# The opening of a hybrid encoder layer: first weight chunk in two depth halves, constants behind the second token tile

## The chip, the cores and the metric

The kernel runs on one core of a Trainium2 chip. The time is in device microseconds, the median of several executions. One core has TensorE (PE, with its own weight-load row PEld), VectorE (DVE), ScalarE (ACT), GpSimd (POOL), SyncE (SP), and 16 DMA engines that serve all queues. In this kernel only SP and POOL issue DMAs.

## The reference, cut to what matters

One encoder layer over two sequences, 1024 tokens (sample) and 512 tokens (prompt), of width 1024:

```
h    = RMSNorm(x) * norm1_g
proj = h @ w_in                    # q, k, v, z, xbc, dt_raw
att  = differential_attention(rope(q), rope(k), v, lam)      # 4 heads
lam  = exp(sum(lq0*lq1)) - exp(sum(lq2*lq3)) + 0.2           # from params
ssm  = bidirectional_ssd(z, silu(conv(xbc)), dt_raw, a_log)  # 8 heads
x    = x + concat(att, ssm) @ w_out
x    = x + expert_choice_SwiGLU_MoE(RMSNorm(x))              # 16 experts
y    = RMSNorm(x)
```

All is float32. Of both operands of the input projection the kernel makes a rounded high part and the rest, a low part, and TensorE accumulates hi*hi + hi*lo + lo*hi: three matmuls for each.

## The kernel before

Tokens go in 12 tiles of 128 (tiles 0 to 7 the sample, 8 to 11 the prompt), in three blocks of four tiles. The input projection of a block runs over 12 weight chunks of 1 MB (2048 float32 per partition: 8 depth slices of 256 columns); two column tiles `m` of 128 columns come from each chunk. There is no planner: each engine has its order written out by hand, and semaphores tie them.

What happens to a chunk `g`: SP loads it (`load`, L479; from chunk 2 on it waits until the low part of chunk g-2 is made), ScalarE copies it to a rounded high part `whi` (`split`, L834), and VectorE subtracts to get the low part `wlo` (`split`, L1288, which is line L1291 in the profile) and raises `w_lo_done`.

What happens to a token tile `t`: POOL loads it to `xin` (`load_tile`, L584; two buffers, so tile 2 waits until tile 0 is transposed). ScalarE squares and sums it and takes a square root (`rms`, L841: L844 and L847), VectorE makes the mean (L1300), the reciprocal (L1302) and the product with the gain (L1305) (`normed`). TensorE transposes it in two groups of four (`turn_tokens`, L2029; line L2039), ScalarE takes the high part out (`tokens_hi`, L854), VectorE the low part (`tokens_lo`, L1313). `ht_lo_done` counts those.

The opening, engine by engine. SP: constants `cst` (448 KB: identity, cumulative masks, rotation), parameters `par` (236.5 KB), then a wait until token tile 1 has landed (L499), then chunks 0 and 1, and the dt weights. POOL: tile 0, tile 1, gain; then tiles 2 and 3 as their buffers come free, and the rope tables. ScalarE: a first copy, two Exp (L883, L884), `rms(0)`, `rms(1)`, `tokens_hi(0)`, `split(0)`, `tokens_hi(1)`, `rms(2)`, `rms(3)`, then in the block `tokens_hi(2)`, `tokens_hi(3)`, `split(1)`. VectorE: the lambda constants (L1350 to L1360), `normed(0)`, `normed(1)`, `tokens_lo(0)`, `split(0)`, `tokens_lo(1)`, `normed(2)`, `normed(3)`; in the block `tokens_lo(2)`, `tokens_lo(3)`, `selectors` (L1371 to L1377), three memsets, the sine table's sign (L1396), `split(1)`. TensorE (L2066 to L2092): transposes of tiles 0 and 1, a wait for the low part of chunk 0 and of both tiles, column tile 0 over the first 256 tokens (`early`, 24 matmuls), transposes of tiles 2 and 3, column tile 1 over the first 256 tokens, a wait for the low parts of all four tiles, then both column tiles over the last 256 tokens (`late`), and column tile 2 onwards over all 512 tokens; column tile 2 needs `w_lo_done` of chunk 1 (L2111).

Semaphores raised once per sequence carry some square roots later in the program (`osum_done`, `orms_done`, `nms_done`, `nrms_done`, `sums_out`, `rt_a`).

Of the kernel before, what the change touches and what calls it, by code (L numbers as in the profile page):

```python
# [11 lines left out]
ALU = mybir.AluOpType  # L12
# [65 lines left out]
def hybrid_encoder(nc, x, w_in, w_out, w_moe, params, consts, rope, gains, y):  # L78
# [7 lines left out]
    def sem(name):  # L86
        return ctx.enter_context(nc.semaphore(name))

    with ctx:
# [185 lines left out]
        osum_done, orms_done, on_done, ot_done, ot_out = (sem("osum_done"), sem("orms_done"), sem("on_done"),  # L275
                                                          sem("ot_done"), sem("ot_out"))
# [10 lines left out]
        sq_done, nsum_done, nms_done, nrms_done = (sem("sq_done"), sem("nsum_done"), sem("nms_done"),  # L287
                                                   sem("nrms_done"))
        sums_out, sums_turned = sem("sums_out"), sem("sums_turned")
# [9 lines left out]
        rt_v, rt_a, rt_p = sem("rt_v"), sem("rt_a"), sem("rt_p")  # L299
        own_dve, own_act, own_pool = sem("own_dve"), sem("own_act"), sem("own_pool")  # L300

# [172 lines left out]
        def _(sp):  # L474
            sp.dma_start(cst[:, :], consts).then_inc(fixed_in, 16)
            sp.dma_start(par[:, :], params).then_inc(fixed_in, 16)

# [103 lines left out]
        def _(pool):  # L581
# [247 lines left out]
        def _(act):  # L829
# [63 lines left out]
            for s, (t0, nt, blocks, cap) in enumerate(SEQS):  # L893
# [130 lines left out]
                act.wait_ge(osum_done, s + 1)  # L1024
                act.activation(asum[:, 2, 0:4 * nt], asum[:, 1, 0:4 * nt], ACT.Sqrt).then_inc(orms_done, 1)
# [99 lines left out]
                act.activation(sums[0:64 * nh, :], pb[6][0:64 * nh, :], ACT.Copy).then_inc(sums_out, 1)  # L1125
                act.wait_ge(nms_done, s + 1)
                act.activation(dts[:, 1, 0:2 * nt], dts[:, 0, 0:2 * nt], ACT.Sqrt).then_inc(nrms_done, 1)
# [35 lines left out]
                act.activation(aff[:, 0:nt // 2], aff[:, 0:nt // 2], ACT.Exp).then_inc(rt_a, 1)  # L1163
# [120 lines left out]
        def _(dve):  # L1284
# [39 lines left out]
            def chosen(s):  # L1324
# [19 lines left out]
                else:  # L1344
# [3 lines left out]
            dve.wait_ge(fixed_in, 32)  # L1348
            lam4 = p_("lam").rearrange("p (i j) -> p i j", i=4)
            own.link(tt(conv_acc[0][:, 0:64], lam4[:, 0, :], lam4[:, 1, :], ALU.mult))  # L1350
            own.link(tt(conv_acc[0][:, 64:128], lam4[:, 2, :], lam4[:, 3, :], ALU.mult))
            own.link(dve.tensor_reduce(lamt[:, 0:2], conv_acc[0][:, 0:128].rearrange("p (i j) -> p i j", i=2), AX.X,
                                       ALU.add))

            own.link(ts(lamt[:, 8:9], p_("sub_g"), 1.0 - LAM_INIT, None, ALU.mult))
            own.link(dve.tensor_reduce(lamt[:, 10:11], c("rot"), AX.X, ALU.add))
            dve.wait_ge(own_act, 3)
            own.link(tt(lamt[:, 4:5], lamt[:, 2:3], lamt[:, 3:4], ALU.subtract))
            own.link(ts(lamt[:, 6:7], lamt[:, 4:5], LAM_INIT, -1.0, ALU.add, ALU.mult))
            own.link(ts(stat[:, 1, :], stat[:, 0, :], -1.0, None, ALU.mult))  # L1360
# [6 lines left out]
            normed(3)  # L1367

# [10 lines left out]
            for s, (t0, nt, blocks, cap) in enumerate(SEQS):  # L1379
# [216 lines left out]
                ts(asum[:, 1, 0:4 * nt], asum[:, 0, 0:4 * nt], 1.0 / P, EPS, ALU.mult, ALU.add).then_inc(osum_done, 1)  # L1596
                dve.wait_ge(orms_done, s + 1)
# [133 lines left out]
                ins.then_inc(nms_done, 1)  # L1731
                dve.wait_ge(nrms_done, s + 1)
# [77 lines left out]
                dve.wait_ge(rt_a, s + 1)  # L1810
# [208 lines left out]
        def _(pe):  # L2019
            mm = pe.matmul  # L2020
            pe.wait_ge(fixed_in, 32)
# [35 lines left out]
            for s, (t0, nt, blocks, cap) in enumerate(SEQS):  # L2057
                ph = 7 * s
                L = nt * P
                for b in blocks:  # L2060
# [8 lines left out]
                    pe.wait_ge(w_lo_done, FIRST_CHUNK[b] + 1)  # L2069
# [504 lines left out]
```

## Time and profile before

| | |
|---|---|
| time, median of 3 runs | 1957.43 us (1954.93 to 1963.57) |
| the profiled execution's own time | 1958.37 us |
| its span, first to last instruction | 1956.6 us |
| mean granted TensorE clock | 0.977 |
| TensorE busy | 1840.7 us, 94% |
| VectorE, ScalarE, GpSimd busy | 75%, 54%, 16% |
| DMA | 325.14 MB, mean 166 GB/s |

Times in a timeline are counted from the span's start, which is the first instruction of any engine. The brackets behind a row tell how long the engine had been idle and what released it. The chain of waits is followed back from the last instruction: it names at each moment the one thing that the end hung on.

### The profile page before, as it was taken

How to read it: one execution, taken by the hardware profiler on the slowest of the kernel's cores; microseconds unless marked ns; L12 is line 12 of the kernel's file. 1: busy time of each engine (PE TensorE's matmuls, PEld its weight loads, DVE VectorE, ACT ScalarE, POOL GpSimd, SP SyncE). 2: the span in 40 equal slices, each digit the busy share in tenths (PEclk: the TensorE clock that was granted, in tenths of full speed). 3: DMA queues.
4: the chain of work that ended last, by engine and by line, in shares of the span. 5: the costliest groups of instructions: out<-in, count | busy, mean ns of one | idle time of the engine just before them, and what ended most of it. 6: DMA issues, size and time to landing. Idle time of an engine off the chain costs nothing.

```text
span 1956.6 us, 31540 instructions
## 1 busy us (share of the span) xinstructions
PE 1840.7 (94%) x11490; PEld 1640.9 (84%) x11490; DVE 1463.4 (75%) x2276; ACT 1062.9 (54%) x1536; POOL 315.3 (16%) x333
## 2 busy tenths in 40 slices
PE   6999998998899999978969999999999999999995
PEld 6888876887679978756868999999999999999994
DVE  4445777998876688787677777778787777878786
ACT  4324337896751533387435565555556555565574
POOL 1000002221950100034210111001121110011110
PEclk9999999999999999988978999999999999999998
DMA  6333230000132523200346777777777777777886
GB/s 209 103 107 131 80 119 11 1 1 1 34 139 79 216 76 105 89 12 17 124 183 226 260 253 245 229 258 246 261 268 254 252 234 240 260 258 247 311 273 238
DMA packets 62756, 325.14 MB, mean 166 GB/s; under 512 B 8336, under 2 KB 14608, under 8 KB 32464
## 3 DMA queue, kind: packets, MB, share of 16 engines
q1 hardware_dynamic: 46640, 265.55, 37.9%
q0 software_dynamic: 16032, 58.47, 10.1%
q8 instruction: 53, 0.87, 0.2%
q14 instruction: 31, 0.25, 0.0%
HBM read 287.55 MB, written 34.87 MB: 165 GB/s over the span
## 4 chain that ended last, share of the span: by engine, by line
PE 80%; DVE 10%; ACT 5%; issue 3%; POOL 1%; DMA 1%; SPq 0%; POOLq 0%; DVEq 0%; ACTq 0%
PE psum L2457 21%; PE psum L2025 10%; PE psum L2027 10%; PE psum L2026 10%; PE psum L2458 9%; PE psum L2480 3%; PE psum L2479 3%; PE psum L2176 3%; PE psum L2155 2%; PE psum L2164 1%; PE psum L2156 1%; DVE wlo L1291 1%; DVE conv_acc L1458 1%; ACT prob L996 1%; PE psum L2253 1%
## 5 line engine op out<-in xcount | busy, mean ns | idle before, releaser
L2457 PE MATMUL psum<-xT,whi 128*128 128x384 f32 x1024 | 295.7, 361 | 1.2 <-DVE xT L2002 1.2
L2457 PE MATMUL psum<-xT,whi_x 128*128 128x384 f32 x1024 | 293.7, 359 | 0.0
L1931 DVE TENSOR_TENSOR wlo_x<-wraw_x,whi_x 128x2048 fp32r<-128x2048 f32 x96 | 218.3, 2286 | 58.9 <-ACT whi_x L1229 58.9
L2458 PE MATMUL psum<-xT,wlo 128*128 128x192 f32 x1024 | 257.3, 251 | 0.0
L2458 PE MATMUL psum<-xT,wlo_x 128*128 128x192 f32 x1024 | 256.4, 250 | 0.0
L2025 PE MATMUL psum<-ht_hi,whi 128*128 128x512 f32 (+1 forms) x624 | 237.7, 381 | 11.9 <-DVE ht_lo L1313 6.5
L2027 PE MATMUL psum<-ht_hi,wlo 128*128 128x512 f32 (+1 forms) x624 | 235.0, 377 | 0.0
L2026 PE MATMUL psum<-ht_lo,whi 128*128 128x512 f32 (+1 forms) x624 | 234.9, 376 | 0.0
L1931 DVE TENSOR_TENSOR wlo<-wraw,whi 128x2048 fp32r<-128x2048 f32 x94 | 213.4, 2282 | 16.2 <-ACT whi L1229 16.1
L2458 PEld LDWEIGHTS psum<-xT,wlo 128*128 128x128 f32 x1024 | 196.9, 192 | 0.6
L2458 PEld LDWEIGHTS psum<-xT,wlo_x 128*128 128x128 f32 x1024 | 195.6, 191 | 0.0
L2457 PEld LDWEIGHTS psum<-xT,whi 128*128 128x128 f32 x1024 | 193.6, 189 | 2.2 <-issue 1.6
L2457 PEld LDWEIGHTS psum<-xT,whi_x 128*128 128x128 f32 x1024 | 192.2, 188 | 0.0
L1229 ACT ACTIVATE whi_x<-wraw_x 128x2048 fp32r<-128x2048 f32 x96 | 179.8, 1905 | 1.6 <-DMA wraw_x<-moe_chunks 1.6
L1229 ACT ACTIVATE whi<-wraw 128x2048 fp32r<-128x2048 f32 x94 | 177.7, 1910 | 2.6 <-DMA wraw<-moe_chunks 2.6
L2025 PEld LDWEIGHTS psum<-ht_hi,whi 128*128 128x128 f32 x624 | 119.5, 192 | 35.6 <-DVE wlo L1291 7.7
L2027 PEld LDWEIGHTS psum<-ht_hi,wlo 128*128 128x128 f32 x624 | 119.3, 191 | 21.2
L2026 PEld LDWEIGHTS psum<-ht_lo,whi 128*128 128x128 f32 x624 | 119.5, 192 | 20.1
L1291 DVE TENSOR_TENSOR wlo<-wraw,whi 128x2048 fp32r<-128x2048 f32 x46 | 105.2, 2287 | 40.2 <-ACT whi L838 40.0
L1241 ACT ACTIVATE hid<-hm 128x192 fp32r<-128x192 f32 x128 | 40.6, 364 | 166.3 <-DVE hm L1946 166.3
L838 ACT ACTIVATE whi<-wraw 128x2048 fp32r<-128x2048 f32 x46 | 87.8, 1909 | 62.4 <-PE psum L2027 62.4
L2025 PE MATMUL psum<-whi,mix_hi 128*128 128x256 f32 x384 | 110.8, 289 | 3.9 <-DVE x L1744 2.3
(382 smaller groups left out, 4077.6 us busy)
## 6 DMA issues: line engine op xcount, KB each, us to landing
wraw<-moe_chunks SPq DMA_DIRECT2D x96, 1024.0 KB, 5.9
wraw_x<-moe_chunks SPq DMA_DIRECT2D x96, 1024.0 KB, 6.7
wraw<-w_in_chunks SPq DMA_DIRECT2D x36, 1024.0 KB, 4.9
wraw<-w_out_chunks SPq DMA_DIRECT2D x8, 1024.0 KB, 5.3
xin<-x POOLq DMA_DIRECT2D x12, 512.0 KB, 5.4
acc_scratch<-x POOLq DMA_DIRECT2D x12, 512.0 KB, 3.3
h_scratch<-h POOLq DMA_DIRECT2D x12, 512.0 KB, 4.0
fin<-acc_scratch SPq DMA_DIRECT2D x11, 512.0 KB, 10.9
```

What stands on the lines that cost most here:

```text
L838: act.activation(whi[:, g % 2, :, :], wraw[:, g % 2, :].rearrange("p (k n) -> p k n", k=KT), ACT.Copy).then_inc(w_hi_done, 1)
L1229: act.activation(moe_hi[i % 4], moe_raw[i % 4].rearrange("p (k n) -> p k n", k=KT), ACT.Copy).then_inc(w_hi_done, 1)
L1291: tt(wlo[:, g % 2, :, :], wraw[:, g % 2, :].rearrange("p (k n) -> p k n", k=KT), whi[:, g % 2, :, :].bitcast(F32), ALU.subtract).then_inc( ...
L1931: tt(moe_lo[i % 4], moe_raw[i % 4].rearrange("p (k n) -> p k n", k=KT), moe_hi[i % 4].bitcast(F32), ALU.subtract).then_inc(w_lo_done, 1)
L2025: mm(out, wh, xh, start=first, stop=False, **kw)
L2026: mm(out, wh, xl, start=False, stop=False, **kw)
L2027: return mm(out, wl, xh, start=False, stop=final, **kw)
L2176: last = mm(pb[6 + (w // 4) % 2][:, (w % 4) * P:(w % 4 + 1) * P], wgtT[:, w % 2, kk * P:(kk + 1) * P], v[:, kk, h * P:(h + 1) * P], start= ...
L2457: mm(bank[:, 0:2 * TOK], hi[:, k, cols], xT[:, k, :], start=(k == 0), stop=False)
L2458: last = mm(bank[:, 0:TOK], lo[:, k, cols], xT[:, k, 0:TOK], start=False, stop=(k == KT - 1))
L2479: mm(bank_p, hid[:, k, P:256], hi[:, :, k, :], start=(k == 0), stop=False)
L2480: last = mm(bank_p, hid[:, k, P:256], lo[:, :, k, :], start=False, stop=(k == KT - 1))
```

## The change

- SP asks for the identity alone (64 KB, with a semaphore of its own, `ident_in`), then for chunk 0 in two depth halves of 512 KB, before it waits for token tile 1. The other constants and the parameters come behind that wait, ahead of chunk 1.
- POOL asks for the gain ahead of token tile 1.
- ScalarE and VectorE split chunk 0 in two halves each, put between the steps of the first two token tiles. ScalarE loads the square root's table ahead of the first token tile.
- The lambda constants (VectorE) and the two Exp (ScalarE) move behind the low and high parts of token tile 3.
- TensorE begins column tile 0 with its first four depth slices once the first half is split, goes on with the other four once the second is, then runs column tile 1 early, and only then transposes tiles 2 and 3.
- Semaphores `osum_done`/`nms_done` become one, `means_ready`, and `orms_done`/`sums_out`/`nrms_done`/`rt_a` one, `roots_ready`, with counts to match.

The diff, cut to the opening; the renamed semaphores are left out:

```diff
         def _(sp):
-            sp.dma_start(cst[:, :], consts).then_inc(fixed_in, 16)
-            sp.dma_start(par[:, :], params).then_inc(fixed_in, 16)
+            sp.dma_start(ident, consts[:, 0:P]).then_inc(ident_in, 16)
+            sp.dma_start(wraw[:, 0, 0:KT * CW // 2], w_in[0][:, 0:KT * CW // 2]).then_inc(half_in, 16)
+            sp.dma_start(wraw[:, 0, KT * CW // 2:], w_in[0][:, KT * CW // 2:]).then_inc(raw_in[0], 16)
...
-                        load(FIRST_CHUNK[b] + j, w_in[j])
+                        if b == 0 and j == 0:
+                            sp.dma_start(cst[:, P:NCST], consts[:, P:NCST]).then_inc(fixed_in, 16)
+                            sp.dma_start(par[:, :], params).then_inc(fixed_in, 16)
+                        else:
+                            load(FIRST_CHUNK[b] + j, w_in[j])
...
             load_tile(0)
+            pool.dma_start(gain[:, :], gains[0]).then_inc(gain_in, 16)
             load_tile(1)
-            pool.dma_start(gain[:, :], gains[0]).then_inc(gain_in, 16)
...
-            act.wait_ge(fixed_in, 32)
+            act.wait_ge(ident_in, 16)
             own.link(act.activation(mark2[0:1, 0:1], ident[0:1, 0:1], ACT.Copy))
-            act.wait_ge(own_dve, 5)
-            act.activation(lamt[:, 2:4], lamt[:, 0:2], ACT.Exp).then_inc(own_act, 1)
-            act.activation(stat[:, 0, :], p_("a_log"), ACT.Exp).then_inc(own_act, 1)
-            own.n = 3
+            use_table(ACT.Sqrt)
+
+            def first_split(ks):
+                return act.activation(whi[:, 0, ks, :], wraw[:, 0, :].rearrange("p (k n) -> p k n", k=KT)[:, ks, :],
+                                      ACT.Copy)
             rms(0)
+            act.wait_ge(half_in, 16)
+            own.step(first_split(slice(0, KT // 2)))
             rms(1)
+            act.wait_ge(raw_in[0], 16)
+            first_split(slice(KT // 2, KT)).then_inc(w_hi_done, 1)
             tokens_hi(0)
-            split(0)
             tokens_hi(1)
...
                     if b == 0:
                         tokens_hi(2)
                         tokens_hi(3)
+                        act.wait_ge(fixed_in, 32)
+                        act.wait_ge(own_dve, 9)
+                        act.activation(lamt[:, 2:4], lamt[:, 0:2], ACT.Exp).then_inc(own_act, 1)
+                        act.activation(stat[:, 0, :], p_("a_log"), ACT.Exp).then_inc(own_act, 1)
+                        own.n = 4
...
             normed(0)
+            dve.wait_ge(own_act, 2)
+            own.step(first_split(slice(0, KT // 2)))
             normed(1)
             tokens_lo(0)
-            split(0)
+            dve.wait_ge(w_hi_done, 1)
+            first_split(slice(KT // 2, KT)).then_inc(w_lo_done, 1)
             tokens_lo(1)
             normed(2)
             normed(3)
+            def lambdas():
+                dve.wait_ge(fixed_in, 32)
+                own.step(tt(conv_acc[0][:, 0:64], lam4[:, 0, :], lam4[:, 1, :], ALU.mult))
+                own.link(tt(conv_acc[0][:, 64:128], lam4[:, 2, :], lam4[:, 3, :], ALU.mult))
...
+                dve.wait_ge(own_act, 4)
+                own.wait()
+                own.link(tt(lamt[:, 4:5], lamt[:, 2:3], lamt[:, 3:4], ALU.subtract))
...
...
                     if b == 0:
+                        lambdas()
                         selectors()
...
-            pe.wait_ge(fixed_in, 32)
+            pe.wait_ge(ident_in, 16)
...
-                    pe.wait_ge(w_lo_done, FIRST_CHUNK[b] + 1)
+                    if b:
+                        pe.wait_ge(w_lo_done, FIRST_CHUNK[b] + 1)
...
                     else:
+                        pe.wait_ge(own_dve, 3)
                         pe.wait_ge(ht_lo_done, 4)
-                        column_tile(0, early)
+                        column_tile(0, early, first)
+                        pe.wait_ge(w_lo_done, 1)
+                        column_tile(0, early, second)
+                        column_tile(1, early)
                         turn_tokens(2)
                         turn_tokens(3)
-                        column_tile(1, early)
                     pe.wait_ge(ht_lo_done, 2 * TPB * (b + 1))
+                    pe.wait_ge(fixed_in, 32)
```

## Rows read from the trace of the kernel before

**Rows 1.** The page, parts 1 and 2: busy time by engine, granted clock by slice.

```profile
PE 1840.7 (94%) x11490; PEld 1640.9 (84%) x11490; DVE 1463.4 (75%) x2276; ACT 1062.9 (54%) x1536; POOL 315.3 (16%) x333
...
PEclk9999999999999999988978999999999999999998
```

**Rows 2.** Windows: from:to, length, busy us (count) of PE PEld DVE ACT POOL, PEclk, DMA.

```profile
19.60:23.40 3.80, 3.78 (x18) 3.80 (x19) 3.05 (x5) 1.52 (x4) 0.00 (x0) 1.00 0.97 322
...
90.00:110.00 20.00, 20.00 (x90) 16.55 (x89) 11.95 (x14) 6.01 (x6) 0.00 (x0) 1.00 0.33 111
```

**Rows 3.** Chain of waits, first 36 us: start us, us, what held it.

```profile
1.31 5.92 DMA xin<-x
...
8.41 1.28 ACT L847
...
22.52 0.21 PE psum L2025
...
27.90 0.12 PE psum L2027
```

**Rows 4.** Timeline of the opening: start us, us, engine, line, operation [idle before].

```profile
8.49 0.91 SPq L482 DMA_DIRECT2D wraw<-w_in_chunks  x2
...
10.14 1.28 DVE L1305 SCALAR_TENSOR_TENSOR xin<-xin,small,gain 128x1024 f32<-128x1024 f32 x1
...
11.52 0.20 ACT L847 ACTIVATE small<-small 128x1 f32<-128x1 f32 x1 [0.57 <-DVE small L1300]
...
11.57 3.69 PE L2039 MATMUL psum<-cst,xin 128*128 128x128 f32 x16 [11.57 <-DVE xin L1305]
...
12.70 0.60 ACT L854 ACTIVATE ht_hi<-psum 128x512 fp32r<-128x512 f32 x1 [0.97 <-PE psum L2039]
...
14.04 1.91 ACT L838 ACTIVATE whi<-wraw 128x2048 fp32r<-128x2048 f32 x1
...
15.98 2.29 DVE L1291 TENSOR_TENSOR wlo<-wraw,whi 128x2048 fp32r<-128x2048 f32 x1 [1.11 <-ACT whi L838]
...
18.19 1.28 DVE L1313 TENSOR_TENSOR ht_lo<-psum,ht_hi 128x512 fp32r<-128x512 f32 x2
...
19.62 0.55 PE L2025 MATMUL psum<-ht_hi,whi 128*128 128x256 f32 x1 [4.35 <-DVE ht_lo L1313]
```

**Rows 5.** DMA queue 0 from 3.5 to 4.0 us, then issues of 0 to 8 us.

```profile
q0 software_dynamic: 6, 0.02, 15.7%
...
xin<-x POOLq DMA_DIRECT2D x2, 512.0 KB, 6.2
...
gain<-gains POOLq DMA_DIRECT2D x1, 512.0 KB, 7.1
```

**Rows 6.** Timeline, from the second transposes to the use of chunk 1.

```profile
24.32 1.91 PE L2039 MATMUL psum<-cst,xin 128*128 128x128 f32 x16
...
25.58 2.48 DVE L1313 TENSOR_TENSOR ht_lo<-psum,ht_hi 128x512 fp32r<-128x512 f32 x4 [2.21 <-ACT ht_hi L854]
...
28.93 0.28 PE L2025 MATMUL psum<-ht_hi,whi 128*128 128x256 f32 x1
...
30.93 2.29 DVE L1291 TENSOR_TENSOR wlo<-wraw,whi 128x2048 fp32r<-128x2048 f32 x1
...
34.70 0.40 PE L2025 MATMUL psum<-ht_hi,whi 128*128 128x512 f32 x1
```

**Rows 7.** Timeline, first and last VectorE instruction of the lambda constants.

```profile
4.75 0.23 DVE L1350 TENSOR_TENSOR conv_acc<-par 128x64 f32<-128x64 f32 x1 [3.85 <-DMA par<-params]
...
6.63 0.17 DVE L1360 TENSOR_SCALAR stat<-stat 128x16 f32<-128x16 f32 x1
```

**Rows 8.** Timeline around the tiles 4 and 5: ScalarE, VectorE, TensorE.

```profile
60.34 0.20 ACT L847 ACTIVATE small<-small 128x1 f32<-128x1 f32 x1 [0.22 <-DVE small L1300]
...
63.79 2.29 DVE L1291 TENSOR_TENSOR wlo<-wraw,whi 128x2048 fp32r<-128x2048 f32 x1
...
67.36 0.39 PE L2025 MATMUL psum<-ht_hi,whi 128*128 128x512 f32 x1
```

More of the change, by code:

```diff
@@ L286, in hybrid_encoder @@
         z_used = sem("z_used")
-        sq_done, nsum_done, nms_done, nrms_done = (sem("sq_done"), sem("nsum_done"), sem("nms_done"),
-                                                   sem("nrms_done"))
-        sums_out, sums_turned = sem("sums_out"), sem("sums_turned")
+        sq_done, nsum_done = sem("sq_done"), sem("nsum_done")
+        roots_ready, means_ready = sem("roots_ready"), sem("means_ready")
+        sums_turned = sem("sums_turned")
         mix_hi_done, mix_lo_v, mix_lo_p = sem("mix_hi_done"), sem("mix_lo_v"), sem("mix_lo_p")
@@ L298, in hybrid_encoder @@
         lg_done = sem("lg_done")
-        rt_v, rt_a, rt_p = sem("rt_v"), sem("rt_a"), sem("rt_p")
+        rt_v, rt_p = sem("rt_v"), sem("rt_p")
         own_dve, own_act, own_pool = sem("own_dve"), sem("own_act"), sem("own_pool")
+        ident_in = sem("ident_in")
+        half_in = sem("half_in")
         idx_ready, cur_ready = sem("idx_ready"), sem("cur_ready")
@@ L1022, in _ @@
                 squares(act, s, nt - 1)
-                act.wait_ge(osum_done, s + 1)
-                act.activation(asum[:, 2, 0:4 * nt], asum[:, 1, 0:4 * nt], ACT.Sqrt).then_inc(orms_done, 1)
+                act.wait_ge(means_ready, 2 * s + 1)
+                act.activation(asum[:, 2, 0:4 * nt], asum[:, 1, 0:4 * nt], ACT.Sqrt).then_inc(roots_ready, 1)
                 use_table(ACT.Exp)
@@ L1124, in _ @@
                 act.wait_ge(nsum_done, s + 1)
-                act.activation(sums[0:64 * nh, :], pb[6][0:64 * nh, :], ACT.Copy).then_inc(sums_out, 1)
-                act.wait_ge(nms_done, s + 1)
-                act.activation(dts[:, 1, 0:2 * nt], dts[:, 0, 0:2 * nt], ACT.Sqrt).then_inc(nrms_done, 1)
+                act.activation(sums[0:64 * nh, :], pb[6][0:64 * nh, :], ACT.Copy).then_inc(roots_ready, 1)
+                act.wait_ge(means_ready, 2 * s + 2)
+                act.activation(dts[:, 1, 0:2 * nt], dts[:, 0, 0:2 * nt], ACT.Sqrt).then_inc(roots_ready, 1)
                 for jo in range(4):
@@ L1162, in _ @@
                 act.wait_ge(rt_v, 2 * s + 1)
-                act.activation(aff[:, 0:nt // 2], aff[:, 0:nt // 2], ACT.Exp).then_inc(rt_a, 1)
+                act.activation(aff[:, 0:nt // 2], aff[:, 0:nt // 2], ACT.Exp).then_inc(roots_ready, 1)
                 if s == 0:
@@ L1347, in _, with first_split @@
             own.link(dve.memset(mark[0:1, :], 0.0))
[L1348 to L1360, printed above, removed]
+            def first_split(ks):
+                return tt(wlo[:, 0, ks, :], wraw[:, 0, :].rearrange("p (k n) -> p k n", k=KT)[:, ks, :],
+                          whi[:, 0, ks, :].bitcast(F32), ALU.subtract)
             normed(0)
+            dve.wait_ge(own_act, 2)
+            own.step(first_split(slice(0, KT // 2)))
             normed(1)
             tokens_lo(0)
-            split(0)
+            dve.wait_ge(w_hi_done, 1)
+            first_split(slice(KT // 2, KT)).then_inc(w_lo_done, 1)
             tokens_lo(1)
@@ L1367, in _ @@
             normed(3)
+            def lambdas():
+                dve.wait_ge(fixed_in, 32)
+                lam4 = p_("lam").rearrange("p (i j) -> p i j", i=4)
+                own.step(tt(conv_acc[0][:, 0:64], lam4[:, 0, :], lam4[:, 1, :], ALU.mult))
+                own.link(tt(conv_acc[0][:, 64:128], lam4[:, 2, :], lam4[:, 3, :], ALU.mult))
+                own.step(dve.tensor_reduce(lamt[:, 0:2], conv_acc[0][:, 0:128].rearrange("p (i j) -> p i j", i=2),
+                                           AX.X, ALU.add))
+                own.step(ts(lamt[:, 8:9], p_("sub_g"), 1.0 - LAM_INIT, None, ALU.mult))
+                own.step(dve.tensor_reduce(lamt[:, 10:11], c("rot"), AX.X, ALU.add))
+                dve.wait_ge(own_act, 4)
+                own.wait()
+                own.link(tt(lamt[:, 4:5], lamt[:, 2:3], lamt[:, 3:4], ALU.subtract))
+                own.link(ts(lamt[:, 6:7], lamt[:, 4:5], LAM_INIT, -1.0, ALU.add, ALU.mult))
+                own.link(ts(stat[:, 1, :], stat[:, 0, :], -1.0, None, ALU.mult))
             def selectors():
@@ L1595, in _ @@
                 dve.wait_ge(o_summed, t0 + nt)
-                ts(asum[:, 1, 0:4 * nt], asum[:, 0, 0:4 * nt], 1.0 / P, EPS, ALU.mult, ALU.add).then_inc(osum_done, 1)
-                dve.wait_ge(orms_done, s + 1)
+                ts(asum[:, 1, 0:4 * nt], asum[:, 0, 0:4 * nt], 1.0 / P, EPS, ALU.mult, ALU.add).then_inc(means_ready, 1)
+                dve.wait_ge(roots_ready, 4 * s + 1)
                 own.link(dve.reciprocal(asum[:, 3, 0:4 * nt], asum[:, 2, 0:4 * nt]))
@@ L1730, in _ @@
                              turned_sums[:, g * nh:(g + 1) * nh, :, 0], 1.0 / 256, EPS, ALU.mult, ALU.add)
-                ins.then_inc(nms_done, 1)
-                dve.wait_ge(nrms_done, s + 1)
+                ins.then_inc(means_ready, 1)
+                dve.wait_ge(roots_ready, 4 * s + 3)
                 own.link(dve.reciprocal(dts[:, 2, 0:2 * nt], dts[:, 1, 0:2 * nt]))
@@ L1809, in _ @@
                 tt(af, lg, per_token(0).to_broadcast([P, 2, half, NE]), ALU.subtract).then_inc(rt_v, 1)
-                dve.wait_ge(rt_a, s + 1)
+                dve.wait_ge(roots_ready, 4 * s + 4)
                 own.link(dve.tensor_reduce(per_token(16), af, AX.X, ALU.add))
@@ L2354, in project @@
                     if u == 0:
-                        pe.wait_ge(sums_out, s + 1)
+                        pe.wait_ge(roots_ready, 4 * s + 2)
                         for j in range(TPB):
```

3 lines of the change are left out of this document (1 added, 2 removed).

## The prediction, made before the changed kernel ran

> **What bounds the kernel now.** I read the page first, for the share of each engine: TensorE is busy 94% of the span, and its clock is granted in full for most slices [rows 1]. Windows of the projection's steady part then show no idle TensorE at all: 20.00 of 20 us [rows 2]. So whatever reaches TensorE later or sooner at the start is carried on through the projection one for one. The opening is the one stretch the change touches, and I read it by the chain of waits and then by the timeline. The chain begins with the load of token tile 0, 1.31 us for 5.92 us, goes through ScalarE's table load at 8.41 [rows 3], the normalised tile at 10.14, the transposes at 11.57, the split of chunk 0 (ScalarE 14.04, VectorE 15.98 to 18.27), the low parts of tile 1 (to 19.47), and only at 19.62 does the first projection matmul run [rows 4]. From there on TensorE is not idle: column 0 early, transposes from 24.32, column 1 early, the late halves from 28.93, column 2 at 34.70 [rows 6].
>
> Two margins matter. The last low part of tiles 2 and 3 is made at 25.58 + 2.48 = 28.06, hidden behind column 1 early, which ends at 28.93. And chunk 1 is split at 30.93 + 2.29 = 33.22, 1.48 us ahead of its use at 34.70 [rows 6].
>
> **The start of the projection.** The table load leaves the chain. Before, tile 0 landed at 7.23 (1.31 + 5.92 [rows 3]); square and read of the sum end at 8.40, the load runs 8.41 to 9.69, and the product starts at 10.14, so 0.45 after the load. Tile 1 shows the same steps without a load: its mean starts 0.18 before the root at 11.52 [rows 4], so with the table there tile 0's root could begin at 8.67 and the product at 9.11. That saves 1.03 us. After landing X0 the product starts at X0 + 1.88 and, 1.28 + 0.15 later (as 10.14 to 11.57), the transposes at X0 + 3.31.
>
> Now the rest, from X0. ScalarE's root ends at X0 + 1.64. The first half of chunk 0 has 1024 elements a partition; by half of 1.91 [rows 4] and some 0.1 fixed I take 1.05, so it ends at X0 + 2.7. Square and sum of tile 1 take 1.15 more, to X0 + 3.85. VectorE finishes tile 0's product at X0 + 3.16, then the first half's low part: between 0.64 (one of the two 512-wide in 1.28) and 2.29 for 2048 [rows 4] lies 1.2, to X0 + 4.38. Mean, root and reciprocal of tile 1 add 0.55, its product 1.28: X0 + 6.22; transposes from X0 + 6.37. Behind it VectorE does in order: two low parts of tile 0 (to X0 + 7.6), the second half of chunk 0 (1.2, to X0 + 8.8), and two of tile 1. Their high parts are there by X0 + 7.5 + 0.6 and + 0.85 more, by the distance 11.57 to 12.70 and ScalarE's pace, so VectorE is the limit: X0 + 10.0, and TensorE starts 0.15 later, at X0 + 10.15. Before, it was 19.62 - 7.23 = 12.39 after landing. The new order is thus worth 2.24 us if X0 stays. The first-half start is worth nothing: the low parts of tile 1 are the last of its three conditions by over a microsecond.
>
> **X0 does not stay.** SP now asks for 64 + 1024 KB ahead of its wait, in place of 684.5 KB. POOL's queue moved nothing until just before 4.0 us [rows 5], when SP's 684.5 KB were nearly through. Some 400 KB more of SP's now lie in the first microseconds of tile 0's load. At the 322 KB per us of a window with a DMA share of 0.97 [rows 2] they cost at most 1.2 us, and at least nothing, if they fit into gaps of POOL's queue. I take 0.7, a little over the middle: X0 = 7.93. Tile 1 is now third in POOL's queue and lands where the gain did, 2.58 + 7.1 = 9.7 (the issue starts 1.28 after 1.31) [rows 5], plus 0.7: 10.4. ScalarE wants it at X0 + 2.7 = 10.63. It is just in time. The start is then 18.08 in place of 19.62: 1.54 earlier. Bounds: 1.0 to 2.2 earlier.
>
> A rule that bears on it, from the Trainium skill, "DMA: Bandwidth & Descriptors", section on queues and arbitration: each DMA engine takes turns between the queues that have work. By it SP's extra bytes would all be served turn by turn with tile 0, and the delay would be the 1.2 rather than the 0.7. The rows only show that the two queues hardly met before.
>
> **The transposes of tiles 2 and 3, moved behind column 1.** This is the step that costs. Before, from start to the late halves: 28.93 - 19.62 = 9.31 us, no idle time. After: column 0 early 4.70 (19.62 to 24.32, its first 18 matmuls at 0.21 us each, the 1.2 GHz level, although the granted clock is written as 1.00 there [rows 2, 3]), column 1 early 24 x 0.12 = 2.88, then the transposes, and from their start to the last low part 28.06 - 24.32 = 3.74, and 0.15: 11.47. The column that covered the way through ScalarE and VectorE now stands ahead of it. TensorE idles some 2 us, and the step costs 2.16. If the clock came up at once, 18 x 0.09 = 1.6 are saved; if it stayed at the lower level through all 48, 30 x 0.09 = 2.7 are lost.
>
> **Chunk 1 is late.** VectorE used to go from the last low part (28.06) to the split (30.93) in 2.87 us, with the selectors, memsets and the sine table. Now the lambda constants are in between: 6.63 + 0.17 - 4.75 = 2.05 before [rows 7], of which some 0.15 are waits the change removes: 1.9 (bounds 1.5 and 3.2, the latter with a table load of 1.28 in the way). The Exp needs its own table again; ScalarE can load it between its last high part, a microsecond before VectorE's last low part, and VectorE's sums, so it is hidden. Behind ScalarE's wait stands the high part of chunk 1; it ends 3.2 after the last low part, VectorE wants it at 4.8. Chunk 1 is ready for TensorE at 1.9 + 2.87 + 2.29 + 0.15 = 7.2 after the last low part. TensorE wants it 0.15 + (34.70 - 28.93) = 5.92 after. It waits 1.3 us, where it had 1.5 to spare.
>
> **Sum.** -1.54 + 2.16 + 1.29 = +1.9 us. Column 2 starts near 36.6. SP's later loads hang on splits that keep their distance to TensorE, which is the bound again, so it stays. The square root's table must come back for tile 4: before, the root ran at 60.34 with none; a load of 1.28 behind the sum's end delays it by 1.08, and chunk 4's low part from 63.79 + 2.29 = 66.08 to 67.16, before its use at 67.36 [rows 8]. Hidden by 0.2 us. The merged semaphores count the same events in the same order, at the same waits: nothing. The bounds together: -2.2 + 2.16 - 1.6 + 0.9 = -0.8, and -1.0 + 2.16 + 2.7 + 2.6 = +6.5.
>
> The profiled execution took 1958.37 (1.8 around its span), so it would be 1960.3; it lies 0.94 above the median, and against that the forecast is 1959.3.
>
> **Rivals.** (a) Faster: the clock is up when column 0 starts, and the loads do not disturb each other. The transposes of tile 1 now end some 2 us before the column, not 4.3, which speaks for it; that it was at the lower level 4.3 us after 16 transposes speaks against. Then -2.2 - 1.6 + 2.16 + 0.9 = -0.8: 1956.6. It decides from the last low part of tile 3 at 27.5 or sooner; then chunk 1 is there at 34.70. (b) The token tiles land later than by 0.7: tile 1 behind 1 MB of weights at over 12 us. For it: its place as last of 2.6 MB; against: POOL's queue moves 4 KB packets at full rate once alone. 1.5 us more: 1960.8. (c) A change of table costs more than its load. In the trace it does not: the load ends at 9.69 and the product follows 0.45 later, the same steps as at tile 1. The cost would be another 1.4 each at the Exp (0.7 of it seen) and at tile 4 (2.46 in place of 1.08, so 1.2 of waiting on chunk 4): 1961.2. The Trainium skill, "ScalarE: Activation LUTs", what a table load costs, says this: 1.28 us and as much again of drain, and that functions of one set should be batched, which the moved Exp breaks. The trace shows the first number and not the second. (d) The change does its work in the opening, and the stretches with a lowered clock later (slices 19 to 23 [rows 1]) fall differently; the three runs before span 8.6 us. Anything from 1955 to 1964.
>
> **Chances.** Forecast 0.60, (a) 0.12, (b) 0.15, (c) 0.06, (d) 0.07. The cases all lie between 1956 and 1962, and the runs' own scatter is about -2.5 and +6 around the median, so the range is 1954.5 to 1964.5. This kernel tells a difference from none at about 0.5%, 9.8 us. Nothing in the opening reaches that: what lies before the first projection matmul is 19.6 us in all. Only (d) in its ends can. Faster 0.03, same 0.93, slower 0.04.
>
> **What would show it.** In the changed trace: no table load between tile 0's sum and root; tile 0 landing near 7.9; the first projection matmul near 18.1 with the wait on tile 1's low part and not on chunk 0; an idle stretch of about 2 us on TensorE behind the transposes of tiles 2 and 3; column 2 at about 36.6 after a wait for chunk 1; no wait for chunk 4. If column 2 starts at 34.7 or before, the prediction's sign is wrong; if the first matmul is later than 19, the DMA term is.

## The result, and the profile after

The changed kernel takes 1963.56 us (median of 20 executions, 1959.1 to 1971.34), the kernel before 1958.60 (20 executions, 1953.26 to 1963.57). The ratio is 1.0027, 95% interval 1.0017 to 1.0036: 5.3 us slower, between 3.3 and 7.1. That is clear of the scatter, though less than the 0.5% up to which the prediction calls the two the same. The profiled execution took 1963.34, its span is 1961.5.

The page of the changed kernel, parts 1 and 2, answers to [rows 1]. Nothing there shows the change, which lies in the first of 40 slices.

```profile
PE 1844.7 (94%) x11490; PEld 1644.4 (84%) x11490; DVE 1462.2 (75%) x2277; ACT 1065.8 (54%) x1540; POOL 310.1 (16%) x333
...
PEclk9999999999999999989988999999999999999998
```

The timeline of its opening (start us, us, engine, line, operation), against [rows 4, 6, 7]. Lines have moved: 849 and 852 are the square and the root, 1365 the half of chunk 0, 1328 the low parts, 2052 the first matmul of a triple, 1306 the split of a whole chunk.

```profile
8.35 1.06 ACT L849 ACTIVATE junk<-xin 128x1024 bf16<-128x1024 f32 x1 [3.91 <-DMA xin<-x]
...
10.24 1.28 DVE L1320 SCALAR_TENSOR_TENSOR xin<-xin,small,gain 128x1024 f32<-128x1024 f32 x1
...
11.67 1.94 PE L2066 MATMUL psum<-cst,xin 128*128 128x128 f32 x8 [11.67 <-DVE xin L1320]
...
15.77 1.22 DVE L1365 TENSOR_TENSOR wlo<-wraw,whi 128x1024 fp32r<-128x1024 f32 x1
...
16.90 1.28 DVE L1328 TENSOR_TENSOR ht_lo<-psum,ht_hi 128x512 fp32r<-128x512 f32 x2
...
18.33 0.55 PE L2052 MATMUL psum<-ht_hi,whi 128*128 128x256 f32 x1 [1.82 <-DVE ht_lo L1328]
...
23.56 1.06 ACT L849 ACTIVATE junk<-xin 128x1024 bf16<-128x1024 f32 x1 [1.95 <-DMA xin<-x]
...
26.80 1.91 PE L2066 MATMUL psum<-cst,xin 128*128 128x128 f32 x16
...
28.07 2.48 DVE L1328 TENSOR_TENSOR ht_lo<-psum,ht_hi 128x512 fp32r<-128x512 f32 x4 [1.42 <-ACT ht_hi L859]
...
30.60 0.39 PE L2052 MATMUL psum<-ht_hi,whi 128*128 128x256 f32 x1 [1.90 <-DVE ht_lo L1328]
...
31.22 1.28 ACT L932 ACT_TABLE_LOAD   x1 [1.72 <-DVE lamt L1387]
...
32.51 0.20 ACT L932 ACTIVATE lamt<-lamt 128x2 f32<-128x2 f32 x1
...
36.39 2.29 DVE L1306 TENSOR_TENSOR wlo<-wraw,whi 128x2048 fp32r<-128x2048 f32 x1
...
38.74 0.50 PE L2052 MATMUL psum<-ht_hi,whi 128*128 128x512 f32 x1 [0.64 <-DVE wlo L1306]
```

The reader is to see four things. The load of the root's table is gone between 8.35 and 10.24, but tile 0 is used 1.1 us later (8.35, not 7.25). The projection starts at 18.33 in place of 19.62, released by `ht_lo` and not by the weights. Behind the transposes from 26.80 TensorE idles 1.90 us and gets tile 3's low part at 30.55. And the Exp table's load at 31.22 begins only after VectorE's sums: VectorE reaches chunk 1 at 36.39, TensorE column 2 at 38.74, where it was 34.70.

Windows of the same stretch (columns as in [rows 2]): in the idle one TensorE has 2 matmuls, and over the next 8.1 us its granted clock is 0.79, where the kernel before had 1.00 throughout.

```profile
28.50:30.60 2.10, 0.21 (x2) 0.00 (x0) 2.10 (x5) 1.00 (x3) 0.70 (x2) 1.00 0.49 154
...
30.60:38.70 8.10, 7.50 (x48) 7.30 (x48) 6.07 (x18) 4.55 (x7) 0.00 (x0) 0.79 0.24 93
```

So the opening takes 4.04 us more. It is passed on: ScalarE's mark at the end of the projection of the sample stands at 306.03 before and 310.19 after, 4.16 later, the next ones at 477.72 and 482.59, and the last of this kind at 1020.00 and 1024.38.

```profile
306.03 0.20 ACT L862 ACTIVATE mark<-mark 1x1 f32<-1x1 f32 x1
```

```profile
310.19 0.20 ACT L867 ACTIVATE mark<-mark 1x1 f32<-1x1 f32 x1
```

Up to the first of these marks the carrying on is exact: from column 2 to the mark it takes 271.3 to 271.5 us in all fourteen traces, before, changed and variants. Behind it one trace tells no more. In the second trace of each kernel (below) the three marks stand at 306.56, 479.78 and 1022.22 before and at 310.19, 481.82 and 1021.06 changed: +3.6, +2.0 and -1.2. Between the first and the last mark the fourteen traces need from 710.6 to 720.4 us, from there to the end of the span 935.5 to 937.3. So most of the scatter arises in that middle stretch. That the opening's loss reaches the end is shown by the 20 executions of each kernel, not by a pair of traces.

### The profile page after: what moved, and what is told of

Its sections match the earlier page's. It is cut to its first block, busy times and chain, and to the rows that moved or that the text cites. A ratio compares the mean times of both kernels' runs of the same rounds, so it can differ in the third digit from the quotient of the medians.

```text
span 1961.5 us, 31548 instructions
## 1 busy us (share of the span) xinstructions
PE 1844.7 (94%) x11490; PEld 1644.4 (84%) x11490; DVE 1462.2 (75%) x2277; ACT 1065.8 (54%) x1540; POOL 310.1 (16%) x333
## 4 chain that ended last, share of the span: by engine, by line
PE 79%; DVE 10%; ACT 5%; issue 3%; POOL 1%; DMA 1%; SPq 0%; POOLq 0%; DVEq 0%; ACTq 0%
PE psum L2489 21%; PE psum L2052 10%; PE psum L2054 10%; PE psum L2053 10%; PE psum L2490 9%; PE psum L2512 3%; PE psum L2511 3%; PE psum L2208 3%; PE psum L2187 2%; PE psum L2196 2%; PE psum L2188 1%; DVE wlo L1306 1%; DVE conv_acc L1485 1%; ACT prob L1011 1%; PE psum L2285 1%
```

## The experiments

Whole executions scatter by 10 us, an opening by much less, so the measure in all of them is the start of column 2, the first 512-wide matmul, beside the ratio. Much of the scatter goes with the clock: over 86 executions of the kernel before, the time falls by 1.14 us for each 0.001 of mean granted clock (correlation -0.82). Corrected by that line to a clock of 0.977, the means are 1958.9 +- 0.2 before and 1963.7 +- 0.4 changed (standard errors): 4.8 us apart.

Theory A: several small costs, one behind the other: an exposed wait behind the moved transposes, loads that delay the token tiles, constants and a table load ahead of chunk 1. Rival B: one of them is the whole loss.

**Both kernels once more.** No edit.

> The changed kernel once more, for its opening alone. Theory A (the tiles' landing times vary from execution to execution, and the changed order is exposed to them): tile 3 is used by ScalarE at 25.3, as in two of its variants, and not at 23.6, and column 2 starts near 39.5 in place of 38.74. Rival (an opening repeats to 0.1 us, differences are the variants' own): 23.6 and 38.7 again.

> The kernel before once more. Theory A: tile 0 is used between 7.2 and 8.2, column 2 starts between 34.7 and 35.5 (the one with the table loaded early had 8.15 and 35.42). Rival: 7.25 and 34.70 again.

Timelines, first of the changed kernel, then of the kernel before (tile 0 at ScalarE; tile 3 there; column 2):

```profile
8.56 1.06 ACT L849 ACTIVATE junk<-xin 128x1024 bf16<-128x1024 f32 x1 [4.14 <-DMA xin<-x]
...
24.51 1.06 ACT L849 ACTIVATE junk<-xin 128x1024 bf16<-128x1024 f32 x1 [2.07 <-DMA xin<-x]
...
38.69 0.50 PE L2052 MATMUL psum<-ht_hi,whi 128*128 128x512 f32 x1 [0.63 <-DVE wlo L1306]
```

```profile
6.91 1.06 ACT L844 ACTIVATE junk<-xin 128x1024 bf16<-128x1024 f32 x1 [0.88 <-DMA xin<-x]
...
35.17 0.40 PE L2025 MATMUL psum<-ht_hi,whi 128*128 128x512 f32 x1
```

Both theories had a part. Column 2 repeats within 0.05 in the changed kernel (38.69) and 0.5 in the other (35.17), so a shift well below 1 us can't be read from one trace. A tile's landing repeats less well: in the changed kernel tile 3 is used at 24.51 here, at 23.56 in the first trace. Against the mean of the two traces of each kernel, 34.9 and 38.7, the opening costs 3.8 us.

The length of column 0 scatters too. The projection's first matmuls are 0.21 us apart, the 1.2 GHz level, and how many of them are varies from trace to trace: 18 and 24 in the two traces of the kernel before (19 and 23 in e4 and e5), 28 and 25 in the two of the changed kernel (14, 13, 27, 17, 28 and 22 in e1, e2, e3, e7, e8 and e10). Each costs 0.09 us.

**Transposes back (e1).** Edit on the changed kernel:

```diff
-                        column_tile(1, early)
                         turn_tokens(2)
                         turn_tokens(3)
+                        column_tile(1, early)
```

> The changed kernel with the transposes of tiles 2 and 3 put back between column 0 early and column 1 early. Measured by the profile's start of column 2 (first 512-wide matmul): 34.70 us before, 38.74 changed. Theory A (several small costs: exposed wait, late token tile 3, constants and Exp table ahead of chunk 1): column 0 still starts near 18.3; tile 3's product ends at 26.65 as in the changed kernel, so its transposes wait for it and the late halves start near 31; the last low part is about 1 us earlier (29.5), so chunk 1 and column 2 come near 37.7: 1 us won of 4. Rival B (the order of the transposes is the whole loss): late halves near 28, column 2 near 34. Time against the kernel before: A +3 us (ratio 1.0015), B 0.

```profile
25.28 1.06 ACT L849 ACTIVATE junk<-xin 128x1024 bf16<-128x1024 f32 x1 [2.95 <-DMA xin<-x]
...
39.94 0.50 PE L2052 MATMUL psum<-ht_hi,whi 128*128 128x512 f32 x1 [0.39 <-DVE wlo L1306]
```

Ratio to before 1.0023 (1.0012 to 1.0033). A miss for both: column 2 came 1.2 later, not 1.0 sooner. Tile 3 was used at 25.28 and its product was ready at 28.37. In this order column 1 stands behind tile 3's transposes, so TensorE waited 1.31 us for tile 2 and 3.42 us for tile 3, which was late. In both traces of the changed order column 1 had covered that. Rival B is out: the order isn't the whole loss, and undoing it alone wins nothing while the tile is late.

**The Exp table early (e2).** Edit: `use_table(ACT.Exp)` behind `tokens_hi(3)`, ahead of ScalarE's two waits.

> The changed kernel with a table load for Exp asked for right behind the high part of tile 3, so that it doesn't stand behind the wait for the lambda sums. Theory A (the load of 1.28 us at 31.22 lies in VectorE's way to chunk 1): the load runs near 29.5, VectorE goes on at 31.6 in place of 32.85, chunk 1 is there at 37.5 and column 2 starts at 37.9, where the late halves end: 0.8 us won. Rival (the load is hidden anyway): column 2 stays at 38.7. Time against the kernel before: about +4 us.

```profile
30.60 1.28 ACT L872 ACT_TABLE_LOAD   x1
...
38.82 0.40 PE L2053 MATMUL psum<-ht_hi,whi 128*128 128x512 f32 x1
```

Ratio 1.0017 (1.0003 to 1.0030). The load now ran 30.60 to 31.88 and the Exp at 32.10, right behind the sums. The opening was 0.9 late by then, since tile 3 was used at 25.66 and TensorE waited 2.07 us for it, and column 2 came at 38.82. TensorE had no wait for chunk 1 left: from the late halves at 31.47 to 38.82 it was busy, at a granted clock of 0.77. So the load cost VectorE 1.27 us (its idle time before the last sums' use went from 1.46 to 0.19). From the late halves to column 2 it took 7.35 us in place of 8.14, the 0.8 us of Theory A; the rest of the 1.27 stood behind TensorE's own lower clock, and tile 3 took back what was won.

**Chunk 0 asked for behind tile 1 (e3).** Edit: the two half loads moved from ahead of SP's wait to behind it.

> The changed kernel with both halves of chunk 0 asked for behind the wait for token tile 1, ahead of the constants. Theory A (1 MB of weights beside the first token tile delays it by 1.1 us): tile 0 is used near 7.2 in place of 8.35, tile 1 lands near 9.7; chunk 0 then lands at 13 to 14.5 and holds the start, column 0 begins at 19 to 19.5 in place of 18.33, and column 2 near 39.5. Rival (the delay of tile 0 comes from POOL's own queue): tile 0 still used at 8.3. Time against the kernel before: +5 to +6 us.

```profile
5.54 1.06 ACT L849 ACTIVATE junk<-xin 128x1024 bf16<-128x1024 f32 x1 [1.13 <-DMA xin<-x]
...
12.16 1.06 ACT L890 ACTIVATE whi<-wraw 128x1024 fp32r<-128x1024 f32 x1 [4.96 <-DMA wraw<-w_in_chunks]
...
20.14 0.55 PE L2052 MATMUL psum<-ht_hi,whi 128*128 128x256 f32 x1 [1.82 <-DVE ht_lo L1328]
...
40.47 0.50 PE L2052 MATMUL psum<-ht_hi,whi 128*128 128x512 f32 x1 [0.66 <-DVE wlo L1306]
```

Ratio 1.0039 (1.0025 to 1.0052). ScalarE has tile 0 at 5.54: 2.8 us sooner than in the changed kernel and 1.7 sooner than before. The loads that SP issues ahead of it are the delay. The weights pay: the first half is used at 12.16, the projection starts at 20.14 (Theory A: 19 to 19.5) and column 2 at 40.47 (39.5).

How the delay comes about can be seen in the DMA queues. POOL's queue (q0) moves the first packet of its first load, issued at 1.31 us in each kernel, at about 2.7 us in e3 and e10, at 3.9 in the kernel before and at 4.5 in the changed one. Until then SP's queue (q1) moves alone. From then on the two share the DMA engines evenly; the changed kernel from 5.0 to 6.5 us (packets, MB, share):

```profile
q1 hardware_dynamic: 79, 0.32, 52.0%
q0 software_dynamic: 76, 0.31, 51.0%
```

**The kernel before with the root's table loaded early (e4).** Edit: `use_table(ACT.Sqrt)` ahead of `rms(0)`.

> The kernel before with one instruction more: the square root's table is loaded behind the two Exp, while ScalarE waits for token tile 0. Theory A (the load was on the chain of the opening): product of tile 0 at 9.1 in place of 10.14; then chunk 0's landing near 13.3 may hold; column 0 starts at 18.6 to 19.1 in place of 19.62, column 2 at 33.7 to 34.2. Time 0.5 to 1 us less than before, below what the runs resolve. Rival (something else was late anyway): column 0 stays at 19.6.

```profile
8.15 1.06 ACT L844 ACTIVATE junk<-xin 128x1024 bf16<-128x1024 f32 x1 [0.70 <-DMA xin<-x]
...
10.75 1.28 DVE L1306 SCALAR_TENSOR_TENSOR xin<-xin,small,gain 128x1024 f32<-128x1024 f32 x1 [0.76 <-DMA gain<-gains]
```

Ratio 1.0004 (0.9994 to 1.0014): no difference. Tile 0 was used at 8.15, and its product waited until 10.75 for the gain, the third load in POOL's queue. Column 0 started at 20.23, outside both forecasts, and column 2 came at 35.42: tile 0 itself landed 0.9 to 1.2 later than in the two traces of the kernel before, with the same loads asked for. From the use of tile 0 to column 0 it took 12.08 us in place of 12.37, so the load's removal is worth 0.3 of its 1.03. The table load was on the chain, but the gain stood right behind it. In the changed kernel, where the gain is asked for ahead of tile 1, the product waits for neither (10.24).

**The moved transposes alone, on the kernel before (e5).** The edit of e1, the other way round.

> The kernel before with one part of the change alone: column tile 1 early ahead of the transposes of tiles 2 and 3. Theory A (the column covered the way through ScalarE and VectorE): TensorE idles 2 us behind the transposes, from 29 to 31; the last low part comes at 31 in place of 28.06, the late halves start at 31.1, and column 2 at 36.9 if TensorE's clock stays, up to 38.4 if it falls in that gap: 2.2 to 3.7 us later, ratio 1.0011 to 1.0019. Rival (the order costs nothing, the loss is in the loads): column 2 at 34.7 to 35.4.

```profile
28.18 1.91 PE L2039 MATMUL psum<-cst,xin 128*128 128x128 f32 x16
...
31.98 0.39 PE L2025 MATMUL psum<-ht_hi,whi 128*128 128x256 f32 x1 [1.89 <-DVE ht_lo L1313]
...
37.84 0.40 PE L2025 MATMUL psum<-ht_hi,whi 128*128 128x512 f32 x1
...
32.00:37.80 5.80, 5.80 (x48) 5.80 (x49) 4.66 (x10) 1.27 (x2) 0.00 (x0) 1.00 0.36 138
```

Ratio 1.0019 (1.0006 to 1.0032). From first matmul (20.16) to the late halves 11.82 us, against 9.31 and 10.12 in the two traces of the kernel before: this part alone costs about 2.1 us (1.7 against the one, 2.5 against the other). Column 2 is at 37.84, after an idle stretch of 1.89 and no lowered clock behind it (1.00).

**Four things together (e6).** Edit on the changed kernel, the core of it:

```diff
+            sp.wait_ge(xin_in[0], 16)           # then the two halves of chunk 0
...
+                            sp.wait_ge(xin_in[1], 32)   # then dt weights, constants, parameters, chunk 2
...
                         tokens_hi(3)
+                        split(1)                # VectorE the same, ahead of lambdas()
                         act.wait_ge(fixed_in, 32)
...
                         turn_tokens(3)
+                        column_tile(1, early)
```

> The changed kernel with its four suspected costs taken away together: SP asks for the halves of chunk 0 only once tile 0 has landed, and for the dt weights, constants, parameters and chunk 2 only once tile 3 has; the transposes of tiles 2 and 3 stand between column 0 and column 1 early again; both parts of chunk 1's split stand ahead of the lambda constants and the Exp. Theory A (those four are the loss): tile 0 used at 5.6, first projection matmul near 17, tile 3 used near 20, no idle stretch on TensorE up to column 2, which starts at 32.5 to 33: 2 us before the kernel before and 6 before the changed one; ratio to before 0.999. Rival (starting weights behind tile 0 costs what it wins): first matmul 19.5 or later and column 2 at 35 or later.

```profile
5.46 1.06 ACT L850 ACTIVATE junk<-xin 128x1024 bf16<-128x1024 f32 x1 [1.03 <-DMA xin<-x]
...
17.92 0.55 PE L2055 MATMUL psum<-ht_hi,whi 128*128 128x256 f32 x1 [1.83 <-DVE ht_lo L1330]
...
33.05 0.40 PE L2055 MATMUL psum<-ht_hi,whi 128*128 128x512 f32 x1
```

Column 2 at 33.05: 5.6 ahead of the changed kernel, 1.9 ahead of the kernel before, close to Theory A's numbers. Ratio 1.0002 (0.9990 to 1.0013). Against the changed kernel the loss is gone; how it is shared among the four isn't shown by this run. Against the kernel before, the 1.9 us are still there at the end of the sample's projection (mark at 304.40, before 306.03 and 306.56) but don't show in the times; the interval's lower end, 2.0 us, just holds them.

**Chunk 1 ahead of the constants (e7), and with the idle stretch filled (e8).** The split lines of e6 alone; then 16 transposes of the identity into a free bank behind those of tiles 2 and 3.

> The changed kernel with both parts of chunk 1's split put ahead of the lambda constants and the Exp, nothing else. Theory A (behind the wait for chunk 1 stands a second limit, TensorE's own late halves at the clock that fell in the idle stretch before them): chunk 1 is there at 34, the late halves still run 30.6 to 37.95 with some 17 matmuls 0.21 us apart, and column 2 starts at 37.95: 0.8 us won of 4. Rival B (chunk 1 was the whole delay after 30.6): column 2 at 36.4.

```profile
25.99 1.06 ACT L849 ACTIVATE junk<-xin 128x1024 bf16<-128x1024 f32 x1 [3.74 <-DMA xin<-x]
...
32.52 0.58 PE L2054 MATMUL psum<-ht_hi,whi 128*128 128x256 f32 x1 [1.41 <-DVE ht_lo L1329]
...
39.79 0.40 PE L2054 MATMUL psum<-ht_hi,whi 128*128 128x512 f32 x1
...
32.50:39.80 7.30, 7.28 (x49) 7.28 (x50) 4.56 (x14) 3.12 (x5) 0.00 (x0) 0.78 0.61 204
```

> The same as the last one, and TensorE does 16 transposes of the identity into an unused bank behind the transposes of tiles 2 and 3, while it would wait for their low parts. Theory A (the clock falls because TensorE stands idle there): granted clock 1.00 from 30 to 37, matmuls 0.12 us apart, column 2 at 36.4, 1.5 us before the last kernel. Rival (the clock falls for another reason, or filling gets in the way): column 2 at 37.9 or later.

```profile
28.88 1.91 PE L2074 MATMUL psum<-cst 128*128 128x128 f32 x16
...
36.66 0.40 PE L2054 MATMUL psum<-ht_hi,whi 128*128 128x512 f32 x1
...
30.80:36.60 5.80, 5.80 (x48) 5.80 (x49) 3.47 (x9) 2.79 (x5) 0.00 (x0) 1.00 0.66 208
```

The ratios are 1.0021 (1.0011 to 1.0032) and 1.0024 (1.0012 to 1.0037). In e7 tile 3 was used at 25.99, the latest of all, so the late halves start at 32.52 and column 2 at 39.79. The distance is what counts: 7.27 us, with a granted clock of 0.78 and no wait for chunk 1. The late halves took 5.77 before, so 1.5 us is the clock. In e8 the same stretch takes 30.80 to 36.66 at 1.00. Filling the gap fits Theory A, but it is not proof. e5 and e10 had an idle stretch of 1.89 and 1.90 us there and kept 1.00. And e8 differs from e7 in more than the filler: in e7 TensorE waited 2.28 us for tile 3, and the tile's eight transposes already ran at the lower level, 1.97 us; in e8 the tile came in time and that wait was missing.

```profile
29.14 1.97 PE L2068 MATMUL psum<-cst,xin 128*128 128x128 f32 x8 [2.28 <-DVE xin L1321]
```

Nor do the times show the 3.1 us between the two traces: e8's ratio is no lower than e7's. At the end of the projection e8 is still ahead by as much (mark at 308.01 against 311.18). Either one trace stands badly for twelve executions, or the time is lost later; that stays open.

**The rebuilt kernel (e6) with TensorE at work from the start (e9).** Edit: 26, 16 and 9 transposes of the identity ahead of tile 0's, tile 1's and column 0.

> The rebuilt kernel of the last set (column 2 at 33.05) with TensorE kept at work from the landing of the identity on: 26 transposes of the identity ahead of tile 0's, 16 ahead of tile 1's, 9 ahead of column 0. Theory A: column 0 starts near 17.9 at the upper clock level, no matmul 0.21 us apart, and column 2 starts at 31.5: 3.3 us ahead of the kernel before; ratio 0.998 to 0.999. Rival (the dummies delay the real transposes, or the clock starts low all the same): column 2 at 33 or later.

```profile
13.88 1.97 PE L2069 MATMUL psum<-cst,xin 128*128 128x128 f32 x8 [2.32 <-DVE xin L1322]
...
15.64 1.86 PE L2075 MATMUL psum<-cst 128*128 128x128 f32 x9
...
21.97 1.28 DVE L1322 SCALAR_TENSOR_TENSOR xin<-xin,small,gain 128x1024 f32<-128x1024 f32 x1
...
33.04 0.40 PE L2055 MATMUL psum<-ht_hi,whi 128*128 128x512 f32 x1
```

Ratio 1.0001 (0.9990 to 1.0012). A miss. The filler at 9.65 ended at 11.6, TensorE idled 2.32 us for tile 1, and the transposes at 13.88 ran at the lower level again (8 in 1.97 us, 9 more in 1.86). Column 0 still went mostly at the upper level, and then TensorE waited for tile 3, whose product ends at 23.25. Column 2 is at 33.04, as without the filler: the time won became a wait for the tile.

**SP's order alone (e10).** The two SP lines of e6.

> The changed kernel with SP's order of the rebuilt one alone: halves of chunk 0 behind tile 0's landing; dt weights, constants, parameters and chunk 2 behind tile 3's. Theory A (in the changed kernel the loads cost little by the time of column 2, since TensorE's order and the constants decide): column 0 starts at 17.9 in place of 18.4, column 2 at 38.2 to 38.4 in place of 38.7. Rival (the loads are the greater part of the loss): column 2 at 36.5 or sooner.

```profile
5.55 1.06 ACT L850 ACTIVATE junk<-xin 128x1024 bf16<-128x1024 f32 x1 [1.17 <-DMA xin<-x]
...
17.42 0.55 PE L2053 MATMUL psum<-ht_hi,whi 128*128 128x256 f32 x1 [1.83 <-DVE ht_lo L1329]
...
37.37 0.50 PE L2053 MATMUL psum<-ht_hi,whi 128*128 128x512 f32 x1 [2.13 <-DVE wlo L1307]
...
29.20:37.40 8.20, 6.05 (x49) 5.85 (x49) 6.09 (x18) 6.00 (x7) 0.00 (x0) 1.00 0.28 103
```

Ratio 1.0016 (1.0005 to 1.0027). Between the two theories: tile 0 at 5.55, start at 17.42, late halves at 29.22, and then 2.13 us of waiting for chunk 1. The loads are worth 1.3 us with all else as changed, more than the 0.3 to 0.5 of Theory A.

**Chunk 1 is the limit in the changed kernel.** In the kernels with the changed order of TensorE it takes, from the late halves to column 2, 8.14 us in both traces of the changed kernel, 8.16 in e3 and 8.15 in e10, whether TensorE's clock was lowered there (the first three) or not (e10). Only with chunk 1 sooner did the distance shrink: 7.35 and 7.27 with the lower clock (e2, e7), 5.86 without it (e8). Before it was 5.77 in both traces.

## Why the prediction was right, and which terms were off

The direction and the places held: an earlier start, an idle stretch of 2 us behind the moved transposes, a wait for chunk 1, none for chunk 4. The time 1963.56 lies inside the range of 1954.5 to 1964.5, near its end. The size was too small: +1.9 us forecast, +4.04 in the opening (3.8 over two traces each) and +5.3 in the ratio, whose interval begins at 3.3. The sum's outer bound of +6.5 holds that, but the time lies past the 1956 to 1962 that the prediction's cases span, and only 0.9 us inside the range: that it fell inside is in part luck. (Cases and scatter together would give 1953.5 to 1968, not the range written; and the lower bound -2.2 + 2.16 - 1.6 + 0.9 is -0.74, not -0.8.) Of the 4.3 us between the forecast 1959.3 and the result, 1.2 is the median before, 1957.43 over 3 executions and 1958.60 over 20. By the prediction's own steps:

- *Start of the projection, -1.54.* It was -1.29 (18.33), and -0.7 in the second trace of each (19.28 to 18.54). The working from tile 0's landing held: landing to start was forecast as 10.15, and it was 18.33 - 8.33 = 10.0. The load term was 0.7, and 1.1 in this pair of traces. But the landing scatters: ScalarE has tile 0 at 7.25, 6.91, 8.15 and 7.80 where the loads are those of the kernel before (both traces, e4, e5), and at 8.35, 8.56, 8.13, 8.65, 8.36 and 8.55 where they are the changed ones (both traces, e1, e2, e7, e8). The means are 0.9 us apart, between the 0.7 taken and the upper bound of 1.2, and don't decide between them. The Trainium skill, "DMA: Bandwidth & Descriptors", "Queues, rings and completion order", says that each DMA engine takes turns between the queues it has work for. From 5.0 to 6.5 us the changed trace agrees (52.0% and 51.0%). Ahead of that it shows something else: POOL's queue starts at 4.5 in place of 3.9.
- *The first half starts nothing.* Right: `ht_lo` released column 0.
- *Moved transposes, +2.16.* The exposed 2 us came (1.90 idle), and e5 shows +2.1 for this part alone. In the changed kernel start to late halves was 12.27 in place of 9.31, +2.96: ten more matmuls than forecast ran at the lower level (28 in place of 18, about 0.09 each), a case the bounds held and the sum did not. That this is the change's doing isn't shown: in the second pair of traces they are 25 and 24, and the step costs 12.01 - 10.12 = +1.89. The mean of both is +2.4, close to the forecast.
- *Chunk 1 late, +1.29.* It was 8.14 - 5.77 = +2.37, the same in both pairs of traces, and the one large miss. The part that failed: "it is hidden", of the Exp table's load. It stood behind the wait for the sums (31.22), and VectorE got the Exp at 32.85 in place of 31.6; e2 moved it and the Exp followed the sums at once. The 3.2 us in the bounds was this case.
- *Not in the prediction:* token tiles 2 and 3 are late. Their landing takes 6.4 us, where it took 4.3 (7.1 and 4.6 in the second traces), since the constants and parameters are now asked for at 10.84 and 11.21 and chunk 1 at 11.68, and fall on them. In e10 and e6, where constants, parameters and dt weights wait for tile 3 and the halves of chunk 0 for tile 0, tile 3 is used at 19.76 and 20.35. In both traces of the changed kernel column 1 early covers it; in e1 it doesn't, and in e2 and e7, where column 0 ran faster, TensorE caught up with the tile and waited 2.07 and 2.28. And the lower clock over the late halves: 1.5 us, hidden behind the wait for chunk 1 and bare once that is gone (e2, e7).
- *Table for tile 4, hidden by 0.2.* Right: chunk 4's split ends at 69.03 + 2.29 = 71.32, used at 71.52.
- *Merged semaphores, nothing.* No run took them back alone. They act between the mark at 306 and the end. From the first mark to the last the four traces without them (both of the kernel before, e4, e5) take 714.0 to 715.8 us, the ten with them 710.6 to 720.4, with means of 715.1 and 713.8; from there to the end the means are 936.3 and 936.4. No cost of theirs shows.
- *Rivals (a), (b) and (d).* (a): the first 28 matmuls ran 0.21 us apart, so the clock was not up, and the loads did disturb each other. (b): tile 0 was later than by 0.7, but tile 1 had landed when SP's wait for it ended at 10.84, 0.4 later than forecast and not at 12, and ScalarE took it at 10.86 straight from the half of chunk 0. (d): later stretches do differ by up to 10 us between traces, but over 20 executions each, and with the clock corrected, 4.8 us are left, most of which is the opening.
- *Rival (c).* Not seen: the load ends at 32.50 and the Exp starts at 32.51. The drain that the Trainium skill, "ScalarE: Activation LUTs", "What ACT_TABLE_LOAD costs", counts with each load is not in this trace. The page's advice to keep functions of one set together holds: the moved Exp cost two loads (31.22 and 64.28), and one of them was on the path.

Open: the opening explains 3.8 to 4.0 us, the ratio says 5.3 (3.3 to 7.1) and the corrected means 4.8. The rest, about 1 us, lies within the uncertainty; no later stretch shows it in both pairs of traces. Open too is why e6's 1.9 us does not show in its times.

## What to carry to other kernels

Before work that covers a latency is moved, name what the engine does in its place: an early start bought by running the cover first is paid back at the next handover. A load asked for sooner takes its bandwidth from those beside and behind it; here the token tiles were the scarcer good. And take a chain's links together: here one removed alone (the table load, the order, the constants) brought column 2 no sooner, and SP's order alone 1.3 us, since the next link stood close behind; all four together brought 5.6.

## What the runs showed of the hardware

- In six traces of kernels that ask for the same loads in the same order up to then (changed, changed again, e1, e2, e7, e8), tile 3 was used at 23.56, 24.51, 25.28, 25.66, 25.99 and 24.80: its landing beside the other loads scatters by 2.4 us.
- The more SP's queue had, the later POOL's began: POOL's first load, issued at 1.31 us in each kernel, moved its first packet at about 2.7 us with 64 KB on SP's queue (e3, e10), 3.9 with 684.5 KB (before) and 4.5 with 64 + 1024 KB (changed). Why it waits is not shown. Once both move, each has half (52.0% and 51.0% from 5.0 to 6.5 us).
- Behind the transposes of tiles 2 and 3 TensorE idled 1.8 to 1.9 us in five traces. In three of them (changed, changed again, e3) the granted clock then was at the lower level for 16 or 17 matmuls, in two (e5, e10) it stayed at the upper one. In e2 and e7 a stretch of 2.07 and 2.28 us for tile 3 came first and one of 1.57 and 1.41 behind it, and the lower level followed, in e7 already between the two. That the idle stretch brings the fall is likely but not shown.
- The profile writes the granted clock as 1.00 over the first matmuls at 19.6 us, which are 0.21 us apart for 256 columns, the 1.2 GHz level; the later ones are 0.12 apart. At the start of these traces the spacing tells the level, not the PEclk column.
- Where two waits stand ahead of an Exp, its table's load began only behind them (31.22); where one wait stood there it ran ahead of it (8.41 in [rows 3]). Whether the number of waits decides was not tried apart. e2's early load (30.60) shows only that a load asked for ahead of the waits runs ahead of them.
